# The first two output tiles of two up projections in full fp32, and the sum of squares moved from TensorE to GpSimd

## The edit

In the two stages the first body is multiplied in full fp32, unsplit weights from `weights_raw` by x times gain in fp32 (`full`), with one 256-column product per k tile and output tile. Four of the weight chunks of each stage are thus not split. The loads are reordered: body 1 goes into the slots first and is split by the stage before, and body 0 is loaded raw behind it. x is squared half on ScalarE, half on GpSimd, and GpSimd adds the 16 squares; TensorE makes one product by ones, in the middle of body 1. VectorE first finishes x, then makes the low parts for body 1; ScalarE makes half of the high parts between its other work and half afterwards. The steps behind the norm move from body 0 to body 1.

```
+def multiply_full(core, pe, prod, operand):
+    for k in range(KT):
+        if k % KG == 0:
+            for t in range(2):
+                pe.wait_ge(core.full_loaded[2 * (k // KG) + t], 16 * (prod.full0 + 1))
+        pe.wait_ge(core.full_ready, KT * prod.full0 + k + 1)
+        for t in range(2):
+            u = 2 * (k // KG) + t
+            last = core.nc.tensor.matmul(core.full_sums[:, t, 0:S], core.raw[:, u, k % KG * P:(k % KG + 1) * P], operand.full[:, k, :],
+                                         start=(k == 0), stop=(k == KT - 1))
+            if k % KG == KG - 1:
+                last.then_inc(core.full_used, 1)
+
+def take_full(core, dve, prod):
+    dve.wait_ge(core.z_free, prod.scaled0 + 2)
+    dve.wait_ge(core.full_used, prod.per_body * (prod.full0 + 1))
+    core.nc.vector.tensor_copy(core.z[:, :, :], core.full_sums[:, :, 0:S]).then_inc(core.acc_free, 2)
+
+def multiply_after_full(core, pe, prod, acc, operand):
+    for t in range(2):
+        for u, (_, k0, nk) in prod.of_tile(t, 1):
...
+            pe.wait_ge(core.low_ready, prod.per_body + prod.chunk0 + u + 1)
+            for pair in range(0, nk, 2):
+                multiply_pair(core, prod, acc, t, u, pair, k0, operand.on(pe))
+            core.last.then_inc(core.slots_free, 1)
+            if u == 1:
+                operand.scale.sum_total(pe)
...
     def act(self, act):                          # Normed, "residual"
+                act.wait_ge(core.x_ready, self.xs + k + 1)
+                core.nc.scalar.activation(self.full[:, k, :], core.x[:, k, :], ACT.Copy, scale=self.g(k)).then_inc(core.full_ready, 1)
+                if k % 2 == 0:
+                    core.nc.scalar.activation(self.x_squares[:, k, :], core.x[:, k, :], ACT.Square).then_inc(core.squared, 2)
+                else:
+                    high_part(core, act, k // 2, core.x[:, k // 2, :], self.g(k // 2))
+            for k in range(KT // 2, KT):
                 high_part(core, act, k, core.x[:, k, :], self.g(k))
...
+    def pool(self, pool):
...
+        for k in range(1, KT, 2):
+            pool.wait_ge(core.x_ready, self.xs + k + 1)
+            core.nc.gpsimd.tensor_tensor(sq[:, k, :], core.x[:, k, :], core.x[:, k, :], ALU.mult).then_inc(core.pool_squared, 1)
+            pool.wait_ge(core.squared, self.squares0 + k + 1)
+            if k == 1:
+                pool.wait_ge(core.pool_squared, self.pool_squares0 + 1)
+                core.nc.gpsimd.tensor_tensor(total, sq[:, 0, :], sq[:, 1, :], ALU.add).then_inc(core.squares_used, 2)
+                continue
+            pool.wait_ge(core.squares_used, self.squares0 + k + 1)
+            core.nc.gpsimd.tensor_tensor(total, total, sq[:, k - 1, :], ALU.add).then_inc(core.squares_used, 1)
+            pool.wait_ge(core.pool_squared, self.pool_squares0 + k // 2 + 1)
+            pool.wait_ge(core.squares_used, self.squares0 + k + 2)
+            core.nc.gpsimd.tensor_tensor(total, total, sq[:, k, :], ALU.add).then_inc(core.squares_used, 1)
...
     def dve(self, dve):                          # Normed, "residual"
-            BEHIND = 2
-            for k in range(KT + BEHIND):
+            for k in range(KT + 1):
                 if k < KT:
                     core.nc.vector.scalar_tensor_tensor(self.y(k), self.y(k), core.v(self.y_gain, k), core.rs[:, :],
                                                         ALU.mult, ALU.mult).then_inc(core.y_scaled, 1)
-                if k >= BEHIND:
-                    low_part(core, dve, k - BEHIND, core.x[:, k - BEHIND, :], self.g(k - BEHIND), self.base)
-                if k < KT:
-                    dve.wait_ge(core.y_scaled, self.ys + k + 1)
-                    core.nc.vector.tensor_tensor(core.x[:, k, :], core.x[:, k, :], self.y(k), ALU.add).then_inc(core.x_ready, 1)
+                if k:
+                    dve.wait_ge(core.y_scaled, self.ys + k)
+                    core.nc.vector.tensor_tensor(core.x[:, k - 1, :], core.x[:, k - 1, :], self.y(k - 1),
+                                                 ALU.add).then_inc(core.x_ready, 1)
+            for k in range(KT):
+                if k == KT // 2:
+                    take_full(core, dve, self.prod)
+                if k == 0:
+                    dve.wait_ge(core.x_ready, self.xs + KT)
+                low_part(core, dve, k, core.x[:, k, :], self.g(k), self.base)
...
     def vector(dve):                             # both up stages
-        for i, t in steps(core, dve, prod, split_low, 0, 1):
-            take_for_scaling(core, dve, prod, acc, i, t)
-            if t == prod.woven:
+        for i, t in steps(core, dve, prod, split_low, 1, 2):
+            if t == 0:
                 scale.variance(dve)
                 scale.refine(dve)
+            take_for_scaling(core, dve, prod, acc, i, t)
...
     def gpsimd(pool):
+        operand.pool(pool)
         scale.ready(pool)
```

More of the change, by code:

```diff
@@ L73, with __init__ @@
 class Product:
-    def __init__(self, bodies, tiles, source, first=None, parts=None, woven=False):
-        self.bodies, self.tiles, self.source = bodies, tiles, source
+    def __init__(self, bodies, tiles, source, first=None, parts=None, woven=False, full=False):
+        self.bodies, self.tiles, self.source, self.full = bodies, tiles, source, full
         self.first, self.parts = first or [0] * len(tiles), parts
@@ L82, in __init__ @@
         self.per_body = len(self.chunks)
-        assert not woven or tiles == [2 * KG, 2 * KG]
+        assert not (woven or full) or tiles == [2 * KG, 2 * KG]
         assert self.per_body % SLOTS == 0 and len(tiles) % 2 == 0
@@ L89, in place @@
         self.chunk0, self.tile0, self.scaled0 = core.chunk, core.tile, core.scaled - unscaled
-        core.chunk += self.bodies * self.per_body
+        self.full0 = core.fulls
+        if self.full:
+            self.chunk0 -= self.per_body
+            core.fulls += 1
+        core.chunk += (self.bodies - self.full) * self.per_body
         core.tile += self.bodies * len(self.tiles)
@@ L96, in of_body, with is_full @@
     def of_body(self, i):
-        if self.woven and isinstance(i, int) and i == 0:
+        if (self.woven or self.full) and isinstance(i, int) and i == 0:
             return sorted(self.chunks, key=lambda c: (c[1], c[0]))
         return self.chunks
+    def is_full(self, i):
+        return self.full and isinstance(i, int) and i == 0
     def of_tile(self, t, i=None):
@@ L171, in __init__ @@
         self.low_ready = self.sem("low_ready")
+        self.full_loaded = [self.sem(f"full_loaded{s}") for s in range(SLOTS)]
+        self.full_used, self.full_ready, self.pool_squared = (self.sem(n) for n in ("full_used", "full_ready", "pool_squared"))
+        self.fulls = 0
+        self.pool_squares = 0
         self.slots_free = self.sem("slots_free")
@@ L227, in accumulators @@
         self.narrow = self.ps("ps_narrow", [P, 4, P], ctx)
+        self.full_sums = self.wide[0][:, :, :].rearrange("p (t b) c -> p t (b c)", t=2)
     def sem(self, name):
@@ L249, in load_chunk, with load_full @@
     sp.dma_start(core.raw[:, u % SLOTS, 0:nk * P], prod.source(i, t, k0, nk)).then_inc(core.loaded[u % SLOTS], 16)
+def load_full(core, sp, prod, u):
+    t, k0, nk = prod.of_body(0)[u]
+    sp.wait_ge(core.low_ready, prod.per_body + prod.chunk0 + u + 1)
+    sp.dma_start(core.raw[:, u, 0:nk * P], prod.source(0, t, k0, nk)).then_inc(core.full_loaded[u], 16)
 def stream(core, sp, prod, following):
@@ L256, in stream @@
     ahead = -(-2 * SLOTS // per)
-    with sp.Fori(0, prod.bodies - ahead) as i:
+    if prod.full:
+        for u in range(per):
+            t, k0, nk = prod.of_body(2)[u]
+            sp.wait_ge(core.full_used, per * prod.full0 + u + 1)
+            sp.dma_start(core.raw[:, u, 0:nk * P], prod.source(2, t, k0, nk)).then_inc(core.loaded[u], 16)
+    with sp.Fori(int(prod.full), prod.bodies - ahead) as i:
         for u in range(2 * SLOTS, per + 2 * SLOTS):
@@ L264, in stream @@
             v = u - prod.bodies * per
-            load_chunk(core, sp, following, v // following.per_body, v % following.per_body)
+            if not following.full:
+                load_chunk(core, sp, following, v // following.per_body, v % following.per_body)
+            elif v < SLOTS:
+                load_chunk(core, sp, following, 1, v)
+            else:
+                load_full(core, sp, following, v - SLOTS)
 def split_high(core, act, n, slot, nk, k0=0):
@@ L297, in body @@
             source = following if v >= per and final else prod
-            if source is not None and not (hold and final and u == per - 1):
+            if source is not None and not (hold and final and u == per - 1) and not prod.is_full(i):
                 nk = source.chunks[v % per if source is prod else v - per][2]
@@ L319, in __init__ @@
     def __init__(self, core, prod):
-        c = prod.chunk0 + SLOTS - 1
+        c = prod.chunk0 + prod.per_body + SLOTS - 1
         self.core, self.n, self.slot = core, (16 * (c // SLOTS + 1), c), SLOTS - 1
```

(135 more changed lines are left out.)

## The computation

```
# end of the first block's mixer (w_out, then ffn_up), and again ffn_down, then ffn1's gate and up
y = mixed @ w_out
x = x + rms_norm(y, post_gain)          # y_scale: needs the sum of squares of y
h = rms_norm(x, pre_gain)               # scale: needs the sum of squares of x
up = h @ ffn_up                         # 2048 -> 11264, split in two halves of 5632
...
x = x + 0.5 * (silu(h @ w_gate) * (h @ w_up)) @ w_down     # the second block's ffn1
```

## Baseline

| what | value |
|---|---|
| median of the runs | 3407.18 us |
| the profiled execution, its span | 3407.3 us |
| TensorE busy, share of the span | 3380.9 us, 99% |
| VectorE, ScalarE, GpSimd busy | 66%, 51%, 16% |
| share of TensorE in the chain that ended last | 95% |
| TensorE's longest idle stretches ahead of the two stages | 4.64 us (ends at 441.52), 4.78 us (ends at 1193.75) |
| granted TensorE clock, 441 to 446 us and 451 to 456 us | 0.50, 1.00 |
| residual add on VectorE (L760), mean of 16 in ffn_up | 418 ns |
| add of squares on GpSimd (L548), 128x256, mean of 56 | 755 ns |

### Profiler output for the unedited kernel

How to read it: one execution, slowest core, us unless ns; L and a number is a source line. 1 busy time by engine, 2 the same in 40 slices (tenths; PEclk the granted TensorE clock), 3 DMA queues, 4 the chain that set the end, 5 groups by cost and what they waited for, 6 DMA issues and landing times.

```text
span 3407.3 us, 59138 instructions
## 1 busy us (share of the span) xinstructions
PE 3380.9 (99%) x19590; PEld 2953.4 (87%) x19590; DVE 2250.2 (66%) x2934; ACT 1746.8 (51%) x2591; POOL 541.1 (16%) x508
## 2 busy tenths in 40 slices
PE   9999999999999999999999999999999999999999
PEld 7898888888888888888888888888888888888888
DVE  7868687777754475555555599856687656556544
ACT  5445565555544455445444455544566544444433
POOL 1204111111100011111100056611100111111000
PEclk9999999999999999999999999999999999999999
DMA  6524545555566645555566655554556555555665
GB/s 210 161 94 147 189 152 185 190 190 186 188 187 190 189 157 187 185 191 189 186 184 191 215 173 177 181 167 157 171 192 196 188 188 186 187 192 186 185 192 171
DMA packets 175601, 616.16 MB, mean 181 GB/s; under 512 B 20864, under 2 KB 21408, under 8 KB 175136
## 3 DMA queue, kind: packets, MB, share of 16 engines
q1 hardware_dynamic: 175088, 609.84, 55.7%
q10 hardware_dynamic: 432, 5.24, 0.4%
HBM read 610.81 MB, written 4.19 MB: 180 GB/s over the span
## 4 chain that ended last, share of the span: by engine, by line
PE 95%; DVE 2%; issue 1%; ACT 1%; DMA 0%; POOL 0%; DVEq 0%; SPq 0%; POOLq 0%; ACTq 0%
PE acc L393 60%; PE acc L396 30%; DVE weights_low L279 1%; PE acc L408 1%; PE ps_scale L603 1%; PE ps_narrow L2297 0%; PE ps_wide L2273 0%; ACT weights_high L272 0%; PE acc L411 0%; DVE halves_memory L494 0%; PE ps_wide L1380 0%; PE ps_wide L1426 0%; PE ps_wide L1390 0%; PE ps_wide L1384 0%; DMA weights_raw<-in_w_diff_branch 0%
## 5 line engine op out<-in xcount | busy, mean ns | idle before, releaser
L393 PE MATMUL acc<-moving_halves,weights_high 128*128 128x512 f32 x6400 | 2039.6, 399 | 1.8 <-DVE x_T L2566 1.8
L279 DVE TENSOR_TENSOR weights_low<-weights_raw,weights_high 128x1024 fp32r<-128x1024 f32 (+2 forms) x1184 | 1450.0, 1237 | 738.0 <-ACT weights_high L272 736.7
L272 ACT ACTIVATE weights_high<-weights_raw 128x1024 fp32r<-128x1024 f32 (+2 forms) x1184 | 1220.6, 1032 | 797.5 <-PE acc L396 771.6
L396 PEld LDWEIGHTS acc<-moving_halves,weights_low 128*128 128x128 f32 x6400 | 1204.1, 188 | 284.2
L396 PE MATMUL acc<-moving_halves,weights_low 128*128 128x256 f32 x6400 | 1259.3, 278 | 0.0
L393 PEld LDWEIGHTS acc<-moving_halves,weights_high 128*128 128x128 f32 x6400 | 980.3, 189 | 13.3 <-issue 9.8
L393 PE MATMUL acc<-gated_halves,weights_high 128*128 128x512 f32 x2024 | 635.6, 395 | 0.0
L488 ACT ACTIVATE cross_products<-acc 128x256 f32<-128x256 f32 x509 | 194.6, 382 | 693.8 <-PE acc L396 693.7
L396 PEld LDWEIGHTS acc<-gated_halves,weights_low 128*128 128x128 f32 x2024 | 380.2, 188 | 89.9
L511 POOL TENSOR_TENSOR stage_scratch<-unscaled,token_scale 128x256 f32<-128x256 f32 x264 | 217.9, 826 | 1302.6 <-DVE unscaled L494 778.2
L396 PE MATMUL acc<-gated_halves,weights_low 128*128 128x256 f32 x2024 | 397.6, 278 | 0.0
(11 more groups left out here) (361 smaller groups left out, 1972.3 us busy)
## 6 DMA issues: line engine op xcount, KB each, us to landing
weights_raw<-in_w_in SPq DMA_DIRECT2D x271, 512.0 KB, 4.0
weights_raw<-in_ffn_up SPq DMA_DIRECT2D x176, 512.0 KB, 4.3
weights_raw<-in_ffn_w_gate SPq DMA_DIRECT2D x176, 512.0 KB, 4.1
weights_raw<-in_ffn_w_up SPq DMA_DIRECT2D x176, 512.0 KB, 4.6
weights_raw<-in_ffn_w_down SPq DMA_DIRECT2D x160, 512.0 KB, 3.9
weights_raw<-in_ffn_down SPq DMA_DIRECT2D x80, 512.0 KB, 4.2
weights_raw<-in_w_out SPq DMA_DIRECT2D x64, 512.0 KB, 3.8
weights_raw<-in_ffn_w_down SPq DMA_DIRECT2D x32, 256.0 KB, 2.7
```

The source lines that it names most:

```text
L272: core.nc.scalar.activation(core.high[:, slot, k0:nk, :].rearrange("p a b -> p (a b)"), core.raw[:, slot, k0 * P:nk * P], ACT.Copy).then_i ...
L279: core.nc.vector.tensor_tensor(core.low[:, slot, k0:nk, :].rearrange("p a b -> p (a b)"), core.raw[:, slot, k0 * P:nk * P], core.high[:, s ...
L393: core.nc.tensor.matmul(acc[:, t % 2, :, :], core.high[:, u % SLOTS, k, :], parts[:, prod.first[t] + k0 + k, :, :], start=(k0 + k == 0), s ...
L396: core.last = core.nc.tensor.matmul(acc[:, t % 2, 0, :], core.low[:, u % SLOTS, k, :], parts[:, prod.first[t] + k0 + k, 0, :], start=False ...
```

## On the chip

The kernel needs nearly the same time, 0.18% more.

The changed kernel takes 3413.17 us (median; 3412.57 to 3414.84) against 3407.3 for the kernel before on the same chips, a ratio of 1.0018 with an interval of 1.0012 to 1.0024: slower by about 5.9 us.

The account below looks back on a forecast made before the run. TensorE was taken to bound the kernel where the change acts; waiting about 13 us for GpSimd's sum, with its clock falling, would lose some 12 us per stage. Forecast 3426 us, range 3398 to 3437.

Parts of the forecast that it names:

- TensorE alone would be done some 4 us earlier in each stage: ffn_up's first body: 32 full fp32 products, 14 us, plus 2.5 for low clock; TensorE alone ends body 1 4 us earlier.
- VectorE makes x at 0.75 us per tile, so x is no limit: First body: VectorE's two operations per tile overlap to about 0.75 us, faster than TensorE's 0.88, so x alone holds nothing up.
- The two engines take turns in SBUF: VectorE and GpSimd take turns in SBUF: a VectorE subtraction lasts 1.79 us beside GpSimd, a GpSimd operation 4.00 beside VectorE.
- GpSimd would be kept out until VectorE waits: GpSimd's 17 us sum runs mostly after 462 us, ending near 477; TensorE waits about 13 us, some 12 lost per stage.
- The forecast's own sum: Per stage, a wait of about 13 us and a falling clock, some 12 us lost; predicted kernel time 3426 us.
- second branch: If VectorE and GpSimd took turns one for one, x would come at about 466 us and the loss be about 6.

## Afterwards

### Why the prediction was wrong in its size

The forecast was 3426 us, 19 us slower than the kernel before; measured were 3413.17 us, 5.9 us slower. The direction came out as forecast, but not by the path that the forecast took, so it owes something to luck.

The main cause of the measured outcome: GpSimd's sum of squares, 23 operations per stage, takes turns with VectorE, which at the same time makes x, the input of all that TensorE does there. With the GpSimd sum left out (one copy in its place) the kernel took 3400.01 us instead of 3413.17. These 13.2 us are more than the whole loss of 5.9; without the sum the changed kernel was 7.1 us faster than the kernel before.

- **TensorE alone would be done some 4 us earlier in each stage.** Right, once GpSimd was out: the stage from its first product to body 2 took 27.97 us (441.67 to 469.64) against 32.10 before, and the kernel gained 7.1 us in the two stages. The forecast took a full fp32 product of 256 columns at 0.44 us and the low clock at the start at 2.5 us. Measured were 0.43 us, and a first body of 16.20 us, 2.4 more than 32 x 0.43, with a granted clock of 0.50 from 441 to 446 us. The gain does not come from the fp32 products, which are the dearer ones: a split k step takes 0.35 us (16 steps in 5.57), so that 32 of them cost 2.6 us less, by an estimate from these rows. It comes from the 15 sums that TensorE no longer makes, 6.5 us at 0.43 each.
- **VectorE makes x at 0.75 us per tile, so x is no limit.** This holds only without GpSimd, where it was 0.73. In the changed kernel it was 1.44, and TensorE, which needs 0.86 per k step, waited.
- **The two engines take turns in SBUF.** Right. The residual add went from 418 to 804 ns with nothing else changed in it. With 15 GpSimd operations per stage instead of 23 a tile of x took 1.20 us, and the kernel 3406.41.
- **The step that failed: GpSimd would be kept out until VectorE waits, do most of its sum late, to 477 us, and TensorE would wait 13 us for it, with its clock falling again.** It was not kept out. Each GpSimd operation ran between two VectorE operations that follow one another without a gap. The sum was done at 463.55 us; TensorE wanted it at 469.83 and waited for nothing, and the granted clock stayed at 1.00 from 451 us on. The forecast had taken one kind of GpSimd operation, 32x512, which lasted 4.00 us beside two VectorE subtractions of 1024 columns, as the rule. The loss was on the other side, in x: the fp32 body took 20.23 us instead of the 16.20 that it takes with the GpSimd sum left out, and the next tile 7.99 instead of 5.77. That tile's low parts begin only when x is done; the first eight take 4.93 us, mostly beside GpSimd's last operations, the other eight 3.25, and a copy of the fp32 sums on VectorE stands between them.
- **The forecast's own sum does not close.** A wait of 13 us less the 4 us saved is 9; what the falling clock adds to make the 12 us lost per stage is not worked out, and two stages at 12 us make 3431, not 3426. For 466 us as the end of x in the second branch, below, it gives no working either.
- **The second branch of the forecast, turns one for one, was the true mechanism but was priced too high**, at a loss of 6 us per stage, with x done at about 466 us. Measured were 2.1 and 2.7 us, with x done at 460.5. The term that was mis-sized is what one GpSimd operation costs VectorE: two tiles of x went from 1.46 to 2.88 us by three operations, 0.47 us each. The only price that the forecast names for such an operation is 0.755 us, GpSimd's own time.
- **What the parts do alone.** The fp32 body with all 16 sums kept on TensorE took 3412.97 us, as slow as the change, because the fp32 products cost TensorE more than the split ones, the 2.6 us per stage above, and no sum is saved. The GpSimd sum with the old split body took 3427.82: there VectorE makes the low parts in the same stretch, and two tiles of x went from 2.26 to 3.62 us, the low parts included. So each half of the change costs time alone. Together they lose no more than the fp32 body does alone, as full fp32 takes the low parts out of the first body and the GpSimd sum takes 15 of the 16 sums out of TensorE.

The Trainium skill, in "SBUF — State Buffer", section "SBUF: two separate sides", says that a VectorE operation with two SBUF inputs and a GpSimd operation that reads SBUF exclude each other, and that the loser is blocked for the whole instruction. The exclusion agrees with the trace, where the VectorE operation behind a GpSimd one takes 0.83 to 0.94 us and the other 0.47. For how long VectorE is blocked the trace does not settle: it lost 0.47 us to a GpSimd operation that the profile shows as 0.72 to 0.91, but such a record begins before the VectorE operation ahead of it has ended, and so holds some waiting of GpSimd's own.

### What to carry to other kernels

Work moved to GpSimd is not free because GpSimd was idle: where VectorE runs two-input SBUF operations on the path at that time, price each 128x256 fp32 GpSimd operation at about half a microsecond of VectorE. Read it in the existing trace before the move: compare the longest and the median duration of the same VectorE operation, and look at what GpSimd does beside the long ones. The trace of the kernel before held such a case: at 468.54 us a VectorE subtraction of 128x1024 took 1.80 us beside a 128x256 GpSimd operation of about 0.72, and the next one, at 471.17, took 1.22 with none beside it. And when an engine gets rid of work, ask which engine's list then sets the pace; here it was VectorE's 0.73 us per tile against TensorE's 0.86, a margin that one GpSimd operation per tile used up.

### What the runs showed of the hardware that was not expected

GpSimd's operation gets its turn between two VectorE operations that follow one another without a gap; so it was in every round of the pattern in the two stages. In the rows GpSimd's record begins first each time (444.11 us, while VectorE's next one begins at 444.35, before the running one ends at 444.43), so that an order of arrival would do as an explanation; no run here tests it. In the kernel before, one 32x512 GpSimd operation lasted 4.00 us in 18 of its 20 calls and 2.25 us at its shortest, beside VectorE subtractions of 1024 columns, though its record, too, begins before theirs (1971.71 against 1972.21); why it is long there, and whether the length of VectorE's operation or the 32 partitions decide it, was not tried.

TensorE's granted clock fell again, to its lower level of 1.2 GHz, within a stage that was only starved. These are the windows of the kernel with the GpSimd sum beside the split body, where TensorE stopped again and again for up to 1.5 us (us of the window; busy time of TensorE, its weight loads, VectorE, ScalarE and GpSimd, each with its count; then the granted clock, the DMA share and GB/s):

```profile
446.00:451.00 5.00, 3.67 (x10) 2.76 (x11) 5.00 (x8) 2.06 (x5) 3.44 (x5) 0.50 0.00 0
...
456.00:461.00 5.00, 3.00 (x13) 1.87 (x11) 5.00 (x8) 1.32 (x3) 3.62 (x6) 0.92 0.00 0
461.00:466.00 5.00, 3.01 (x9) 2.13 (x8) 5.00 (x10) 2.14 (x5) 3.08 (x4) 0.50 0.00 0
```

The clock is 0.50, then 0.92 in a stretch in which TensorE was busy for 3.00 of 5 us, then once more 0.50. In the changed kernel, with stops of 0.54 to 0.60 us, it stayed at 1.00 from 451 us on. By the profile before, all of 451 to 466 us ran at 1.00.
